# Output chunks inside the last value sweep of a hybrid encoder layer, an 18th weight slot, and tables later in the queue

**Profiler page.** How to read it: one execution, slowest core, us unless ns; L and a number is a source line. 1 busy time by engine, 2 the same in 40 slices (tenths; PEclk the granted TensorE clock), 3 DMA queues, 4 the chain that set the end, 5 groups by cost and what they waited for, 6 DMA issues and landing times.

```text
span 705.3 us, 8475 instructions; the slowest of 8 cores (697.8 to 705.3 us)
## 1 busy us (share of the span) xinstructions
PE 673.3 (95%) x3010; PEld 453.4 (64%) x3010; DVE 586.1 (83%) x848; ACT 554.2 (79%) x878; POOL 0.2 (0%) x4
## 2 busy tenths in 40 slices
PE   9999999999999999999989999999999889889886
PEld 5877777777778887655656666666665445445543
DVE  4578789898977645789989999999998888888985
ACT  4665968888767645679989999999997878788883
POOL 0000000000000000000000000000000000000000
PEclk9999999999999999999999999999999999999999
DMA  8996765755643899999999999999999999999992
GB/s 217 335 324 227 239 203 179 225 193 184 226 133 119 307 291 301 322 343 331 342 348 341 325 344 344 343 335 330 346 336 348 339 335 336 347 339 333 344 331 77
DMA packets 29815, 203.91 MB, mean 289 GB/s; under 512 B 3467, under 2 KB 3467, under 8 KB 6155
## 3 DMA queue, kind: packets, MB, share of 16 engines
q1 hardware_dynamic: 29773, 203.37, 86.3%
HBM read 202.83 MB, written 0.52 MB: 288 GB/s over the span
## 4 chain that ended last, share of the span: by engine, by line
PE 42%; DMA 29%; DVE 17%; ACT 8%; issue 3%; SPq 1%; ACTq 0%; DVEq 0%
DMA w_raw<-w_up_dram 19%; DVE w_low L820 14%; PE acc L1127 8%; PE acc L1129 8%; PE acc L1128 8%; DMA w_raw<-w_in_dram 5%; DMA w_raw<-w_down_dram 5%; ACT w_high L527 5%; PE side L1127 4%; PE side L1128 4%; PE side L1129 4%; PE acc L1371 2%; ACT up_conv L527 1%; DVE up_conv L966 1%; ACT up_middle_tap L527 1%
## 5 line engine op out<-in xcount | busy, mean ns | idle before, releaser
L820 DVE TENSOR_TENSOR w_low<-w_raw,w_high 128x1024 fp32r<-128x1024 f32 x373 | 439.1, 1220 | 85.3 <-ACT w_high L527 83.2
L527 ACT ACTIVATE w_high<-w_raw 128x1024 fp32r<-128x1024 f32 (+1 forms) x377 | 383.0, 1055 | 86.9 <-PE acc L1129 32.1
L1127 PE MATMUL side<-w_high,h_high 128*66 128x512 f32 (+1 forms) x448 | 179.0, 400 | 10.6 <-DVE w_low L820 10.3
L1128 PE MATMUL side<-w_low,h_high 128*66 128x512 f32 (+1 forms) x448 | 176.6, 394 | 0.0
L1129 PE MATMUL side<-w_high,h_low 128*66 128x512 f32 (+1 forms) x448 | 176.2, 393 | 0.0
L1127 PEld LDWEIGHTS side<-w_high,h_high 128*66 128x66 f32 (+1 forms) x448 | 62.9, 140 | 60.9 <-DVE w_low L820 25.8
L1127 PE MATMUL acc<-w_high,h_high 128*128 128x512 f32 x240 | 94.4, 393 | 0.1
L1129 PE MATMUL acc<-w_high,h_low 128*128 128x512 f32 x240 | 93.6, 390 | 0.0
L1128 PE MATMUL acc<-w_low,h_high 128*128 128x512 f32 x240 | 93.5, 390 | 0.0
L1129 PEld LDWEIGHTS side<-w_high,h_low 128*66 128x66 f32 (+1 forms) x448 | 62.9, 140 | 41.0 <-issue 0.4
L1128 PEld LDWEIGHTS side<-w_low,h_high 128*66 128x66 f32 (+1 forms) x448 | 63.0, 141 | 35.6 <-issue 0.4
(11 more groups left out here) (157 smaller groups left out, 567.4 us busy)
## 6 DMA issues: line engine op xcount, KB each, us to landing
w_raw<-w_up_dram SPq DMA_DIRECT2D x88, 1024.0 KB, 29.8
w_raw<-w_down_dram SPq DMA_DIRECT2D x42, 1024.0 KB, 32.4
w_raw<-w_in_dram SPq DMA_DIRECT2D x38, 1024.0 KB, 6.6
w_raw<-w_out_dram SPq DMA_DIRECT2D x16, 1024.0 KB, 8.9
x_first<-x_t_dram SPq DMA_DIRECT2D x4, 512.0 KB, 9.8
w_raw<-w_in_dram SPq DMA_DIRECT2D x4, 512.0 KB, 11.2
x_raw<-x_t_dram SPq DMA_DIRECT2D x4, 512.0 KB, 23.5
w_raw<-w_down_dram SPq DMA_DIRECT2D x3, 512.0 KB, 31.8
```

The lines of the kernel that those rows point to most:

```text
L527: return nc.scalar.activation(*args, **kwargs)
L820: v.tensor_tensor(w_low[:, u % SPLITS, :], raw(u // 2)[:, HALF * half:HALF * (half + 1)], w_high[:, u % SPLITS, :].bitcast(F32), ALU.subtr ...
L1127: mm(bank, high(j), wh, start=first and j == 0, stop=False)
L1128: mm(bank, high(j), wl, start=False, stop=False)
```

**Old kernel.**

- median of 3 runs: 708.13 us (705.58 to 708.16)
- profiled execution: 707.1 us, span of its slowest core 705.3 us
- spans of the 8 cores: 697.8 to 705.3 us, granted clock 0.994 to 0.998
- busy share TensorE, VectorE, ScalarE: 95%, 83%, 79%
- moved by DMA: 203.91 MB, mean 289 GB/s
- constants and late parameters: 610.5 KB and 321.0 KB

**Computes.**

```python
h  = rmsnorm(x, norm1_g)
u  = h @ w_in                                   # 2048 -> 5120
a_out = conformer_conv_group(u[..., :2048])     # GLU, DWConv31, LayerNorm, swish -> 1024
b_out = dilated_attention_group(u[..., 2048:])  # q | k | v, 8 heads of 128 -> 1024
x  = x + concatenate([a_out, b_out]) @ w_out    # 2048 -> 2048
h2 = rmsnorm(x, norm2_g)
g, v = split(DWConv3(h2 @ w_up))                # 2048 -> 2 * 5632
x  = x + (silu(g) * v) @ w_down                 # 5632 -> 2048
```

**Patch.** Three things change. The eight output chunks of the convolution half (kg 0 and 1) move up: two columns' worth, four chunks, between the second, third and fourth chunk of the last value sweep, the other four behind its last chunk. The first two output columns then sum their early part in a bank that the attention used, are copied out and added to the residual separately. The slots are given out in another order, base slots 0 to 2 again among them, and an 18th slot is laid over the bias table, the probabilities and half of the constants. The constants and the late parameters are issued behind chunk 7 and not ahead of chunk 5.

```diff
+TABLES_AFTER = 7
-K_ID = 0
-K_DIST = K_ID + P
+K_DIST = 0
 K_LOGN = K_DIST + S
-K_MEAN = K_LOGN + S
+K_ID = K_LOGN + S
+K_MEAN = K_ID + P
...
-    plan += v[1]
-    assert len(plan) == C_OUT
-    plan += [("out", n, kg, n) for kg in range(4) for n in range(OUT_COLS)]
+    conv_out = [[("out", n, kg, n) for kg in range(2)] for n in range(OUT_COLS)]
+    plan += v[1][0:2] + conv_out[0] + v[1][2:3] + conv_out[1] + v[1][3:]
+    plan += conv_out[2] + conv_out[3]
+    plan += [("out", n, kg, n) for kg in range(2, 4) for n in range(OUT_COLS)]
...
-SLOTS = S_MIX + 1
-SLOT_ORDER = [0, 1, 2, 4, 5, S_V_HIGH, S_V_LOW, S_CONV, 3, S_KEY_ROWS, 6, 7, 8, 9, S_KEY_HIGH, S_KEY_LOW]
-
-LATER_ORDER = SLOT_ORDER + [S_MIX]
-RESIDUAL_AFTER = C_OUT + len(SLOT_ORDER)
+S_LAST = S_MIX + 1
+SLOTS = S_LAST + 1
+SLOT_ORDER = [0, 1, 2, 4, 5, S_V_HIGH, S_V_LOW, S_CONV, S_KEY_ROWS, 3, 6, 7, 0,
+              1, S_KEY_HIGH, S_KEY_LOW, 2, 8]
+
+LATER_ORDER = [9, 4, S_LAST, 5, S_V_HIGH, S_V_LOW, S_CONV, S_KEY_ROWS, 3, 6, 7, 0, 1, S_KEY_HIGH, S_KEY_LOW, 2, S_MIX, 8]
+RESIDUAL_AFTER = C_OUT + 16
+EARLY_COLS = 2
...
-        SCORE = [[64, 65, 66, 70], [75, 76, 77, 78]]
-        PROBS = [[66, 68, 70, 72], [77, 78, 79, 82]]
-        PV = [[73, 73, 74, 74], [81, 82, 84, 87]]
+        V_LAST = [2 * plan.index(("v", 1, kg, 9)) + 2 for kg in range(DT // KC)]
+        EARLY_END = 2 * plan.index(("out", 0, 1, 0)) + 2
+        SCORE = [[64, 65, 66, 70], [75, 76, 80, 81]]
+        PROBS = [[66, 68, 70, 72], [80, 81, 82, 86]]
+        PV = [[73, 73, 74, 74], [90, 91, 92, 94]]
...
-                    sp.wait_ge(unit_done, 2 * (C_OUT - DT // KC + (slot - S_TOKENS) // 2 + 1))
+                    sp.wait_ge(unit_done, V_LAST[(slot - S_TOKENS) // 2])
...
+                elif slot == S_LAST:
+
+                    sp.wait_ge(probs_turned, HEADS)
...
-            sp.dma_start(con[:], consts).then_inc(const_in, 16)
-            sp.dma_start(par[:, P_G2:], params[:, P_G2:]).then_inc(params_in, 16)
             for c in range(5, CHUNKS):
                 fetch(c)
+                if c == TABLES_AFTER:
+                    sp.dma_start(con[:], consts).then_inc(const_in, 16)
+                    sp.dma_start(par[:, P_G2:], params[:, P_G2:]).then_inc(params_in, 16)
...
+                if u == EARLY_END:
+                    act.wait_ge(unit_done, u)
+                    for half, cells in enumerate(early_out):
+                        activate(cells, attn_o[0:QROWS, NCOL // 2 * half:NCOL // 2 * (half + 1)], ACT.Copy
+                                 ).then_inc(early_ready, 1)
...
+                if u == X2_EARLY:
+                    dve.wait_ge(res_in, 16)
+                    dve.wait_ge(early_ready, 2)
+                    dve.wait_ge(unit_done, 2 * plan.index(("out", 1, 1, 1)) + 2)
+                    for at, early in ((0, early_out[0]), (NCOL // 2, early_out[1]), (NCOL, attn_o[0:QROWS, :])):
+                        cols = slice(at, at + early.shape[1])
+                        v.tensor_tensor(res[0:QROWS, cols], res[0:QROWS, cols], early, ALU.add
+                                        ).then_inc(early_added, 1)
...
-                    if first:
+                    early = n < EARLY_COLS and kg < 2
+                    if first and n == 0:
+                        pe.wait_ge(swish_done, KC)
+                    elif first and n == 1:
+                        pe.wait_ge(early_ready, 2)
+                    if u % 2 == 0 and (kg == 2 if n < EARLY_COLS else kg == 0):
                         pe.wait_ge(v_low_ready, KEYS + n + 1)
```

More of the change, by code:

```diff
@@ L147, in chunk_plan @@
     plan += [q[0][0], k[1][0]] + q[0][1:] + [k[1][1]] + q[1][0:2] + [k[1][2]] + q[1][2:] + [k[1][3]]
-    plan += v[1]
-    assert len(plan) == C_OUT
-    plan += [("out", n, kg, n) for kg in range(4) for n in range(OUT_COLS)]
+    conv_out = [[("out", n, kg, n) for kg in range(2)] for n in range(OUT_COLS)]
+    plan += v[1][0:2] + conv_out[0] + v[1][2:3] + conv_out[1] + v[1][3:]
+    plan += conv_out[2] + conv_out[3]
+    plan += [("out", n, kg, n) for kg in range(2, 4) for n in range(OUT_COLS)]
+    assert len(plan) == C_FFN
     for g in range(GROUPS):
@@ L206, in hybrid_encoder_layer @@
         par, o = place("channel_params", [P, P_ALL], F32, 0)
-        con, o = place("constants", [P, K_ALL], F32, o)
         qk_gain, o = place("qk_gain", [P, 1], F32, o)
@@ L286, in hybrid_encoder_layer @@
         up_mid, e = place("up_middle_tap", [P, 2, KC * ROWS], F32, e)
+        hid_third, _ = place("hidden_parts_third", [P, KC, 2 * ROWS], F32R, e)
         square_out, e = place("square_out", [P, NCOL], F32, e)
@@ L294, in hybrid_encoder_layer @@
         conv, o = place("conv", [P, CT, QROWS], F32, o)
-        assert last <= o
+        early_half, e = place("early_out_half", [P, NCOL // 2], F32, last)
+        assert e <= o
         q_rows, _ = place("q_rows", [P, C], F32, o)
@@ L309, in hybrid_encoder_layer @@
         probs, o = place("probs", [P, 2, S], F32, o)
-        hid_third, _ = place("hidden_parts_third", [P, KC, 2 * ROWS], F32R, o)
         assert last <= o
+        assert o <= last + slot_bytes // 2 and K_ID == HALF
+        con, _ = place("constants", [P, K_ALL], F32, last + slot_bytes // 2)
+        place_slot(S_LAST, last)
         acc = ctx.enter_context(nc.psum_tensor("acc", [P, 4, S], F32))
@@ L320, in hybrid_encoder_layer @@
         hid = (hid_pair[:, 0], hid_pair[:, 1], hid_third)
+        early_out = (par[0:QROWS, P_CW:P_CW + NCOL // 2], early_half[0:QROWS, :])
+        assert P_CW + NCOL // 2 <= P_LG
         def param(c):
@@ L391, in hybrid_encoder_layer @@
         last_summed, last_out_ready = sem("last_summed"), sem("last_out_ready")
+        early_ready, early_added = sem("early_ready"), sem("early_added")
         def arrivals(c):
@@ L418, in hybrid_encoder_layer @@
         K_SQUARE, K_PREP, K_SCALE, K_TURN = (24, 72), (25, 72), (29, 73), ((31, 36), (74, 75))
-        SCORE = [[64, 65, 66, 70], [75, 76, 77, 78]]
-        PROBS = [[66, 68, 70, 72], [77, 78, 79, 82]]
-        PV = [[73, 73, 74, 74], [81, 82, 84, 87]]
+        V_LAST = [2 * plan.index(("v", 1, kg, 9)) + 2 for kg in range(DT // KC)]
[3 more added lines that the diff above has]
+        PV = [[73, 73, 74, 74], [90, 91, 92, 94]]
         LN_TURN, LN_BACK = (71, 72), 74
         X2_ADD = [2 * (C_OUT + 3 * OUT_COLS + n + 1) for n in range(OUT_COLS)]
+        X2_EARLY = X2_ADD[0] - 2
         X2_TURN = [u + 2 for u in X2_ADD]
@@ L619, in attention @@
                     act.wait_ge(pv_done, b + 1)
-                    activate(mix_high[:, CT + HB * b:CT + HB * (b + 1), :], tiles(attn_o, QROWS), ACT.Copy
+                    activate(mix_high[:, CT + HB * b:CT + HB * (b + 1), :], tiles((attn_o, score)[b], QROWS), ACT.Copy
                              ).then_inc(heads_high_ready, 1)
@@ L954, in attention @@
                     at = slice(CT + HB * b, CT + HB * (b + 1))
-                    v.tensor_tensor(mix_low[:, at, :], tiles(attn_o, QROWS), mix_high[:, at, :].bitcast(F32),
+                    v.tensor_tensor(mix_low[:, at, :], tiles((attn_o, score)[b], QROWS), mix_high[:, at, :].bitcast(F32),
                                     ALU.subtract).then_inc(heads_low_ready, 1)
@@ L1076, in _ @@
                     dve.wait_ge(unit_done, u)
-                    dve.wait_ge(res_in, 16)
+                    if m < EARLY_COLS:
+                        dve.wait_ge(early_added, m + 2)
                     cols = slice(NCOL * m, NCOL * (m + 1))
@@ L1279, in attention @@
                             if b:
-                                pe.wait_ge(swish_done, KC)
+                                pe.wait_ge(max_ready, HEADS)
                             else:
                                 pe.wait_ge(conv_rows_ready, 2)
-                        dst = tiles(attn_o, QROWS)[:, hh, :]
+                        dst = tiles((attn_o, score)[b], QROWS)[:, hh, :]
                         for blk in range(KEYS):
@@ L1340, in _ @@
                         pe.wait_ge(conv_low_ready if kg < 2 else heads_low_ready, kg % 2 + 1)
-                    done = multiply(u, acc[0:QROWS, n, :], lambda j: mix_high[:, kt + j, :],
+                    first, last = kg % 2 == 0 and u % 2 == 0 if n < EARLY_COLS else first, early and kg == 1 and u % 2 == 1 or last
+                    done = multiply(u, attn_o[0:QROWS, :] if early else acc[0:QROWS, n, :], lambda j: mix_high[:, kt + j, :],
                                     lambda j: mix_low[:, kt + j, :], first, last)
@@ L1351, in _ @@
                         elif part == 0:
-                            pe.wait_ge(max_ready, HEADS)
+                            pe.wait_ge(heads_low_ready, 2)
                         else:
-                            pe.wait_ge(heads_low_ready, 2)
+                            pe.wait_ge(early_added, EARLY_COLS + 1)
                     done = multiply(u, side[0:QROWS, part, :], lambda j: h2_high[:, kt + j, :],
```

**Forecast.** The prediction took weight transfers to bound the kernel's second half. From 708.1 us it subtracted 3.5 us around the value sweep and 2 us at the start, forecasting 702.6 us, range 697.5 to 707.5.

**Outcome.** The kernel now needs 0.66% less time.

The changed kernel takes 703.6 us (median of 9 runs, 701.51 to 704.88), the kernel before 708.16 us in the same rounds (705.58 to 711.16). The ratio is 0.9934, 95% interval 0.9917 to 0.9951: 0.66%, or 4.7 us, faster. A second comparison, in rounds where the kernel before took 705.65 us, gave the same ratio, 0.9934 (0.9920 to 0.9949). The profiled execution took 703.09 us, with spans of 694.0 to 701.3 us, against 697.8 to 705.3 us before.

A forecast was written before the change was run, and what follows sets the result against it.

The forecast's parts named there:

- What bounds the kernel: Second half, 500 to 600 us: weight transfers bind, DMA 1.00 busy, so the end moves only by earlier transfer gains.
- The 3.5 us around the sweep: Between 260 and 300 us: attention spread over the sweep and reused slots 0, 1, 2 fill the queue, gaining 3.5 us.
- the two thirds: Share of the 5.2 us transfer deficit between 260 and 300 us that the change should fill: 3.5 us.
- The strongest way to slower: Last sweep chunks end 11 us later, slots open late, queue empty 4 us near 250 us: 712 us; slower 0.09.
- The start: 40 to 80 us: 931 KB of tables leave a weight chunk's way, TensorE's 2.0 us idle reach the weight stream, 2 us.
- The 18th slot: Extra slot in the weight queue: claimed to bring nothing where the queue is already full.

**Why the prediction was right, and where it wasn't.**

**The forecast** was 702.6 us, range 697.5 to 707.5, with 3.5 us from a fuller queue around 230 to 300 us and 2 us from the start. Measured were 703.6 us, ratio 0.9934 (0.9917 to 0.9951), 4.7 us less than before.

**What bounds the kernel.** It was read as bound by weight transfers in its second half, so that only bytes moved earlier count. The runs bear this out. From 320 to 680 us all eight profiles show 339 to 341 GB/s in the mean of eight cores, and the times come in the order of the bytes moved by 320 us: 79.5 MB with the whole change, 77.8 MB before, 76.9 MB in the slowest variant. The Trainium skill, HBM Reference, in Specifications (TRN2), states about 358 GB/s for a core when both cores of its memory domain stream; the 340 GB/s measured here lie 5% below it.

**The main cause.** The gain is made by two edits that only pay together: the output chunks inside the last value sweep, and a slot order that puts reused slots 0 and 1 ahead of token slots 8 and 9. The DMA queue takes its slots in order. Before, it waited 11.7 us for the third sweep chunk and then 14.3 us for the turned probabilities, and the transfers fell to 293 GB/s from 260 to 265 us and to 227 from 280 to 285 us in the mean of eight cores (180 and 175 on the profiled core). After, they ran at 342 and 327. The first wait is gone: slot 0 now holds the third sweep chunk itself and opens when that chunk is split, at about 255.5 us on the profiled core, 6.5 us before slots 8 and 9 opened in the kernel before. The second wait is 8.8 us. With the tables left early, the rest of the change gave 0.9952 (0.9939 to 0.9966), 3.4 us. How they divide between the two holes was not tried alone; by the rates of the whole change, 1.4 us lie from 260 to 280 us and 2.1 us from 280 to 300 us.

**The 3.5 us around the sweep** came out, but part of that is luck. The forecast took two thirds of a shortfall of 5.2 us, read off one core from 260 to 300 us. In the mean of eight cores the shortfall against 340 GB/s was 3.9 us, and the change closed 3.5 us of it, nearly all: one figure was too high and the other too low. Of the two waits the forecast named the one for the turned probabilities as a source of the loss. The 11.7 us wait for the third sweep chunk it didn't name, and the two thirds had no row behind them. That the attention comes earlier isn't enough: with it kept and only the slots put back, the gain was gone.

**Either edit without the other loses.** Each was taken out of the changed kernel, with late tables and 18th slot kept; neither was put alone into the kernel before. With the chunks interleaved but slots 8 and 9 ahead in the queue, the kernel took 1.0053 of the time before. The queue stood 18.0 us behind the third sweep chunk, which ends 7 us later, mainly by the two output chunks set before it, and the transfers fell to 5 GB/s from 265 to 270 us on the profiled core, 72 in the mean of eight. With the new order but the chunks behind the sweep and the second heads' attention back at its old units, the ratio was 1.0044. The queue stood 12.5 us before slot 0, and the eight cores averaged 150 GB/s from 265 to 275 us; part of that loss may be a 1.8 us wait of TensorE for the early sum's copy. The Trainium skill, DMA: Bandwidth & Descriptors, in Anatomy of one DMA (told there of DMAs issued by GpSimd; here SyncE issues them), states that a wait for a semaphore is held at the issuing sequencer, and that the DMA engines themselves don't wait. The trace agrees: while the queue waited for that 18.0 us the engines drained what they had, and their share then fell to 0.02.

**The strongest way to slower** was that the sweep ends late, token slots open late and the queue stands empty, for 712 us. The mechanism is real, and the new slot order is what averts it. Its price was set at 4 us over the kernel before. With slots 8 and 9 ahead of 0 and 1 the kernel took 3.7 us more than the kernel before, with the later tables' gain in it, and 8.4 us more than the changed kernel (1.0053 less 0.9934); the hole came between 260 and 270 us and not near 250.

**The start: the mis-sized term.** The step was that TensorE's 2.0 idle us between 40 and 80 us become 2 us of time once the tables stand behind chunk 7. The idle time did vanish: all eight cores are busy for the whole 40 us. Moving the tables alone gave 0.9980 (0.9967 to 0.9992), 1.4 us, and putting them back into the changed kernel cost 1.3 us by the ratios, 0.9 us by the medians. So the term measured about 1 to 1.4 us and not 2. The 2.0 us were read off one core; in the mean of eight cores TensorE idled 1.7 us there. The rest is open and near what the runs resolve. With the sweep's queue full, part of the early lead is lost again by 320 us: the late tables put 0.2 MB more across there, 0.5 us at 340 GB/s.

**The 18th slot.** It was said to bring nothing. Without it the ratio was 0.9946 (0.9928 to 0.9964), and the rate from 320 to 680 us stayed at 340.0 GB/s. From 300 to 320 us the rate was lower, 327 against 343 GB/s, worth 1.0 us, but by 320 us only 0.1 MB fewer were across, worth 0.3 us. So it isn't the main cause, and whether it brings anything up to 1 us stays open.

**What to carry to other kernels.**

Where one in-order queue feeds slots that open at different times, the order of the slots and the order of the work are one decision: list for each place in the queue when its slot opens, and change both together. Before an item is credited with a gain, take it out alone; here the two halves of one good edit lost 0.4 to 0.5% each without the other. In a kernel that is later bound by transfers, count the bytes across at the moment the queue fills, and in the mean of all cores. A MB is 2.9 us at 340 GB/s; here the count gave the order of the runs, and their sizes to about 1 us.

**What was not expected of the hardware.**

A hole in one core's transfers shows beside a peak in those of another. In the kernel before, from 260 to 265 us, first core 4, then core 5:

```profile
260.00:265.00 5.00, 5.00 (x26) 4.03 (x25) 1.75 (x5) 2.06 (x3) 0.00 (x0) 1.00 0.63 180
```

```profile
260.00:265.00 5.00, 5.00 (x27) 4.02 (x26) 1.97 (x7) 2.23 (x4) 0.00 (x0) 1.00 0.97 393
```

The same holds for cores 0 and 1 (367 and 208 GB/s), 2 and 3 (211 and 375) and 6 and 7 (365 and 241): in each such pair one core falls and the other moves more than the steady 340. Each core's windows are counted from its own start, and no run tests what ties the two.

In a window of 5 us the DMA share doesn't tell the rate either. Core 4 of the kernel before, behind its hole:

```profile
265.00:270.00 5.00, 5.00 (x26) 4.11 (x26) 1.00 (x4) 2.88 (x5) 0.00 (x0) 1.00 0.98 400
270.00:275.00 5.00, 5.00 (x24) 3.93 (x23) 3.48 (x5) 2.66 (x5) 0.00 (x0) 1.00 1.00 298
```

At nearly the same share the rate is 400 and then 298 GB/s, 349 over both. In the mean of eight cores it is 344 and 300, and 322 over both. So a single window at share 1.00 doesn't show a lower steady rate, and the ledger uses rates over longer stretches.
